# Input projection of a hybrid decoder layer: order of loads and of the norm's sums of squares

**Trace summary.** The page is one execution under the profiler, slowest core; times in us unless marked ns, Lnnn a source line. Parts: engine busy times, 40 slices in busy tenths (PEclk is TensorE's granted clock), DMA queues, the critical chain, the costliest instruction groups (busy, mean ns, idle before and its releaser), DMA issues.

```text
span 1111.2 us, 20764 instructions; the slowest of 8 cores (1104.0 to 1111.2 us)
## 1 busy us (share of the span) xinstructions
PE 1032.3 (93%) x7560; PEld 596.3 (54%) x7560; DVE 650.2 (59%) x1119; ACT 564.2 (51%) x844; POOL 146.1 (13%) x167
## 2 busy tenths in 40 slices
PE   3898999889998858999999999999999999999995
PEld 1454567555655534655555555555555555555553
DVE  1363312468877746664565798888888887113324
ACT  3334454657665655536554476666666665012111
POOL 0000000000000000000000034444444435000000
PEclk9899999999999989999999999999999999999998
DMA  9585965723120939103000003222222224802324
GB/s 224 146 174 157 212 138 98 156 60 106 31 87 2 153 102 205 73 1 58 1 1 1 1 8 53 38 39 39 38 39 39 38 40 71 139 1 61 62 61 122
DMA packets 53603, 85.39 MB, mean 77 GB/s; under 512 B 28032, under 2 KB 41472, under 8 KB 51456
## 3 DMA queue, kind: packets, MB, share of 16 engines
q0 software_dynamic: 10320, 35.68, 19.7%
q1 hardware_dynamic: 43184, 48.39, 16.1%
HBM read 107.14 MB, written 12.58 MB: 108 GB/s over the span
## 4 chain that ended last, share of the span: by engine, by line
PE 81%; DVE 6%; DMA 5%; ACT 4%; issue 3%; DVEq 0%; ACTq 0%; POOL 0%; POOLq 0%; SPq 0%
PE psall L495 56%; PE psall L867 14%; PE psall L699 5%; PE psall L619 5%; DVE attnT L1268 3%; DMA w_in<-w_in 3%; DMA xs<-xb 1%; PE psall L593 1%; ACT rec L963 1%; DMA wdn<-w_down 1%; ACT rec L965 1%; PE psall L856 1%; DVE t L1225 1%; DVE p L1285 0%; ACT e_sb L980 0%
## 5 line engine op out<-in xcount | busy, mean ns | idle before, releaser
L495 PE MATMUL psall<-hf,wup 128*128 128x412 bf16 (+1 forms) x1760 | 308.3, 336 | 0.1
L495 PEld LDWEIGHTS psall<-hf,wup 128*128 128x128 bf16 x1760 | 170.4, 97 | 137.7 <-issue 0.4
L867 PE MATMUL psall<-act,wdn 128*128 128x410 bf16 (+1 forms) x880 | 158.9, 336 | 0.9 <-DMA wdn<-w_down 0.9
L1505 POOL TENSOR_TENSOR act<-tg,tv 128x410 bf16<-128x410 f32 (+1 forms) x110 | 116.3, 1058 | 313.0 <-ACT tg L1139 312.9
L867 PEld LDWEIGHTS psall<-act,wdn 128*128 128x128 bf16 x880 | 85.7, 97 | 68.8 <-issue 1.2
L1151 ACT ACTIVATE tv<-psall,vecs 128x410 f32<-128x410 f32 (+1 forms) x110 | 76.2, 692 | 64.4 <-PE psall L495 64.4
L1404 DVE SCALAR_TENSOR_TENSOR tv<-psall,vecs,tv 128x410 f32<-128x410 f32 (+1 forms) x110 | 70.7, 643 | 47.3 <-ACT tv L1151 47.3
L1151 ACT ACTIVATE tg<-psall,vecs 128x410 f32<-128x410 f32 (+1 forms) x110 | 76.1, 692 | 37.8 <-PE psall L495 37.8
L495 PE MATMUL psall<-hown,wb 128*128 128x410 bf16 (+1 forms) x480 | 91.8, 337 | 2.5 <-DVE convT L1233 1.6
L1425 DVE TENSOR_TENSOR xres<-psall,xres 128x410 f32<-128x410 f32 (+1 forms) x40 | 23.3, 583 | 118.3 <-PE psall L867 118.3
L1164 ACT ACTIVATE sqz<-xres 128x410 bf16<-128x410 f32 (+1 forms) x40 | 21.3, 543 | 132.4 <-DVE xres L1425 132.4
(11 more groups left out here) (132 smaller groups left out, 1370.7 us busy)
## 6 DMA issues: line engine op xcount, KB each, us to landing
wup<-w_up POOLq DMA_DIRECT2D x22, 512.0 KB, 6.1
xs<-xb SPq DMA_DIRECT2D x7, 1536.0 KB, 9.5
yT<-xres SPq DMA_DIRECT2D x16, 410.0 KB, 6.1
wdn<-w_down POOLq DMA_DIRECT2D x8, 704.0 KB, 15.1
xres<-xT SPq DMA_DIRECT2D x3, 1640.0 KB, 21.1
xs<-xb SPq DMA_DIRECT2D x4, 1024.0 KB, 7.1
vscr<-vst SPq DMA_DIRECT2D x32, 128.0 KB, 5.3
V<-vscr SPq DMA_DIRECT2D x8, 512.0 KB, 6.6
```

The costliest lines, as they stand in the source:

```text
L495: m = t.matmul(out, lhsT=lhsT, rhs=rhs, start=i == 0, stop=i == len(pairs) - 1)
L867: x = t.matmul(bank(b, n), lhsT=wdn3[oc][:, q, :], rhs=act_of(j, q)[:, 0:n], start=q == 0, stop=q == NPAIR - 1)
L1505: g.tensor_tensor(out=act_of(j, q)[:, 0:n], in0=tg[i % 3][:, 0:n], in1=tv[i % 3][:, 0:n], op=ALU.mult).then_inc(s_ab, 1)
```

**Old kernel.**

| what | value |
|---|---|
| median of 3 executions | 1115.73 us (1114.71, 1115.73, 1290.55) |
| the profiled execution: time, span of the slowest core | 1112.73 us, 1111.2 us |
| spans of the eight cores | 1104.0 to 1111.2 us |
| TensorE (matmul) busy over the span | 1032.3 us (93%) |
| VectorE, ScalarE busy | 650.2 us (59%), 564.2 us (51%) |
| chain that ended last, by engine | TensorE 81%, VectorE 6%, DMA 5%, ScalarE 4%, issue 3% |
| stage of the input projection | from the start to about 204 us |

**Task.**

```python
def rms_norm(x, g):
    xf = x.astype(jnp.float32)
    y = xf * lax.rsqrt(jnp.mean(xf * xf, axis=-1, keepdims=True) + EPS)
    return (y * g.astype(jnp.float32)).astype(x.dtype)

def hybrid_mixer(h, ...):              # h = rms_norm(x, g_mix), 1024 wide
    proj = h @ w_in                    # q, k, v (512 columns each), and three gates
    ...
# memory: mem_n = rms_norm(mem, g_mem); k = mem_n @ w_xk; v = mem_n @ w_xv
```

**Patch.**

- The K weights are asked for right behind the V weights, without waiting for them to land; x of the third block and of the fourth then wait for the K weights.
- x has three buffers in place of two (the third lies where the first value tiles of the attention come later), so a load waits for the norm three places back.
- "st" takes 2 chunks in place of 8: VectorE first adds the squares of chunks 4 to 7 to those of chunks 0 to 3, then chunks 2 and 3 to 0 and 1, in place, in bf16.
- In the context blocks "st" stands behind all V groups (before: behind the first two); c4 also squares o0's x, ahead of c5.
- The memory's norm moves from o0 to o1, its projections M from o1 to o4 to o2 to o5, its weights and the attention's tables are asked for later, the Q weights one block earlier.

```diff
--- before.py
+++ after.py
@@ -105,7 +105,7 @@
     G_V, G_K, G_Q = 0, 1, 2
     W_COL = {G_V: 2, G_K: 1, G_Q: 0}
     w_in3 = [v3(sb(f"w_in{g}", (33984, 42176, 107840)[g], 8 * 512, BF16), 8) for g in range(3)]
-    xs = [sb(f"xs{i}", 153088 + 12416 * i, 8 * MAXN) for i in range(2)]
+    xs = [sb(f"xs{i}", (153088, 165504, 134656)[i], 8 * MAXN) for i in range(3)]
     hN = [sb(f"hN{i}", 177920 + 6144 * i, 8 * 384, BF16) for i in range(2)]
     hown3 = v3(sb("hown", 75008, 8 * NH, BF16), 8)
     vst = [sb(f"vst{i}", 191808 + 1024 * i, 512, BF16) for i in range(NVST)]
@@ -175,7 +175,7 @@
         return vecs[:, c:c + 1]
 
 
-    d_vecs, d_x = sem("d_vecs"), [sem(f"d_x{i}") for i in range(2)]
+    d_vecs, d_x = sem("d_vecs"), [sem(f"d_x{i}") for i in range(3)]
     d_win = [sem(f"d_win{g}") for g in range(3)]
     d_wb = [sem(f"d_wb{i}") for i in range(2)]
     d_wm = [sem(f"d_wm{i}") for i in range(2)]
@@ -192,7 +192,7 @@
     s_ones = sem("s_ones")
     s_warm = sem("warm_act")
     s_sq1, s_st1, s_ln1, s_rs1 = sem("sq1_act"), sem("stat1_pe"), sem("ln1_act"), sem("rstd1_act")
-    s_h1 = sem("h1_dve")
+    s_sm1, s_h1 = sem("sqsum1_dve"), sem("h1_dve")
     s_pg1, s_ea1, s_ed1 = sem("proj_pe"), sem("projevac_act"), sem("projevac_dve")
     s_bg, s_c1, s_u1, s_k1, s_cv1, s_halo = (sem("bcx_pe"), sem("csb_act"), sem("u_dve"), sem("convtap_dve"), sem("conv_dve"),
                                              sem("halo_dve"))
@@ -222,14 +222,14 @@
     BL = [("c", i) + CTX[i] for i in range(len(CTX))] + [("o", i) + OWN[i] for i in range(len(OWN))]
     NB, NC = len(BL), len(CTX)
 
-    NL = list(range(NC + 1)) + ["m"] + list(range(NC + 1, NB))
+    NL = list(range(NC + 2)) + ["m"] + list(range(NC + 2, NB))
     norm_no = {k: a + 1 for a, k in enumerate(NL)}
 
     def xin(k):
 
         a = norm_no[k] - 1
         n = 256 if k == "m" else BL[k][3]
-        return xs[a % 2][:, 0:8 * n], d_x[a % 2], 16 * (a // 2 + 1)
+        return xs[a % 3][:, 0:8 * n], d_x[a % 3], 16 * (a // 3 + 1)
 
     def normed3(k):
 
@@ -251,16 +251,20 @@
         kind, i, t0, n = BL[j]
         vs = [("V", t_) for t_ in tiles_of(j)]
         ks = [("K", oc) for oc in range(4)]
+        norm = lambda k: [("st", k), ("ln", k), ("h", k)]
         if kind == "c":
-            return [("sq", j + 1)] + vs[0:2] + [("st", j + 1), ("ln", j + 1), ("h", j + 1)] + vs[2:] + ks
+            ahead = [("sq", NC)] if j == NC - 2 else []
+            own = [] if j == NC - 1 else [("sq", j + 1)]
+            return own + vs + norm(j + 1) + ks[0:2] + ahead + ks[2:]
         qs = [("Q", oc) for oc in range(4)]
         if i == 0:
-            return ([("sq", "m")] + vs + [("st", "m"), ("ln", "m"), ("h", "m")] + [("sq", j + 1)] + ks
-                    + [("st", j + 1), ("ln", j + 1), ("h", j + 1)] + qs)
+            return [("sq", j + 1)] + vs + norm(j + 1) + ks + qs
+        if i == 1:
+            return [("sq", "m")] + vs + norm("m") + [("sq", j + 1)] + ks + norm(j + 1) + qs
+        m = [("M", 2 * (i - 2) + k) for k in range(2)]
         if j == NB - 1:
-            return vs + ks + qs
-        m = [("M", 2 * (i - 1) + k) for k in range(2)]
-        return [("sq", j + 1)] + vs + [("st", j + 1), ("ln", j + 1)] + m[0:1] + ks + [("h", j + 1)] + qs + m[1:2]
+            return vs + m[0:1] + ks + m[1:2] + qs
+        return [("sq", j + 1)] + vs + m[0:1] + norm(j + 1)[0:2] + ks + [("h", j + 1)] + m[1:2] + qs
 
     orders = [order_of(j) for j in range(NB)]
 
@@ -504,9 +508,9 @@
 
         def stat1(k):
             n = 256 if k == "m" else BL[k][3]
-            pe.wait_ge(s_sq1, norm_no[k])
+            pe.wait_ge(s_sm1, 2 * norm_no[k])
             b = bank_no["st", k]
-            sums(b, normed3(k), 8, n, s_st1)
+            sums(b, normed3(k), 2, n, s_st1)
             free[b] = (s_ln1, norm_no[k])
 
         def group(j, what, k):
@@ -1233,11 +1237,21 @@
             v.tensor_tensor(out=convT3[:, oc, t0 + l0 - E0:t0 + n - E0], in0=t1[:, l0:n],
                             in1=bank(F_BANK[(bcx_no["B", oc, j] - 1) % 2], n - l0, l0), op=ALU.mult).then_inc(s_cv1, 1)
 
+        def sqsum(k):
+            m, n3 = norm_no[k], normed3(k)
+            dve.wait_ge(s_sq1, m)
+            v.tensor_tensor(out=n3[:, 0:4, :], in0=n3[:, 0:4, :], in1=n3[:, 4:8, :], op=ALU.add).then_inc(s_sm1, 1)
+            dve.wait_ge(s_sm1, 2 * m - 1)
+            v.tensor_tensor(out=n3[:, 0:2, :], in0=n3[:, 0:2, :], in1=n3[:, 2:4, :], op=ALU.add).then_inc(s_sm1, 1)
+
+        sqsum(0)
         h_of(0)
         for j in range(NB):
             kind, i, t0, n = BL[j]
             for what, k in orders[j]:
-                if what == "h":
+                if what == "st":
+                    sqsum(k)
+                elif what == "h":
                     h_of(k)
                 elif what == "K" and ev_no[j, what, k][0] == "dve":
                     dve.wait_ge(s_pg1, pg_no[j, what, k])
@@ -1447,18 +1461,18 @@
 
         m_no = sorted((pg_no[key], key[2]) for key in pg_no if key[1] == "M")
         load_w(G_V)
-        pool.wait_ge(d_win[G_V], 16)
         load_w(G_K)
         for j in range(NB):
             for what, k in orders[j]:
                 if what == "h":
-                    if k == 3:
+                    if k == 2:
                         pool.wait_ge(s_h1, norm_no[k])
                         load_w(G_Q)
-                    if k == "m":
+                    if k == NC + 1:
+                        pool.wait_ge(s_h1, norm_no[k])
                         load_m(0)
                         load_m(1)
-                    if k == NC + 1:
+                    if k == NC + 3:
                         pool.wait_ge(s_h1, norm_no[k])
                         for hp in range(3):
                             g.dma_start(out=tab[hp], in_=tbh[:, 1536 * hp:1536 * hp + 1536]).then_inc(d_tab, 16)
@@ -1516,8 +1530,8 @@
 
         def load_x(k):
             out, d, at = xin(k)
-            if norm_no[k] > 2:
-                sp.wait_ge(s_h1, norm_no[k] - 2)
+            if norm_no[k] > 3:
+                sp.wait_ge(s_h1, norm_no[k] - 3)
             c0 = 0 if k == "m" else 8 * sum(BL[j][3] for j in range(k))
             src = memb if k == "m" else xb[:, c0:c0 + 8 * BL[k][3]]
             sy.dma_start(out=out, in_=src).then_inc(d, 16)
@@ -1542,17 +1556,20 @@
         sy.dma_start(out=vecs, in_=vecs_d[:, :]).then_inc(d_vecs, 16)
         sp.wait_ge(d_x[0], 16)
         load_x(1)
+        sp.wait_ge(d_win[G_K], 16)
         load_x(2)
+        load_x(3)
         for j in range(NB):
             for what, k in orders[j]:
-                if what == "h" and norm_no[k] + 2 <= len(NL):
-                    load_x(NL[norm_no[k] + 1])
+                if what == "h" and norm_no[k] + 3 <= len(NL):
+                    load_x(NL[norm_no[k] + 2])
                 elif what == "V":
                     sp.wait_ge(s_ea1, ev_no[j, what, k][1])
                     sy.dma_start(out=vscr3[128 * k:128 * k + 128], in_=v3(vst[k % NVST], 4)).then_inc(d_vst[k % NVST], 16)
             if j == NB - 2:
                 for i in range(NVST):
                     sp.wait_ge(d_vst[i], 16 * 2)
+                sp.wait_ge(s_h1, norm_no[NB - 2])
                 load_v16(0, 0)
 
         for i in range(NVST):
```

**Estimate beforehand.** TensorE was taken to bound the stage from the first keys on, weights before that. 5.5 + 6 - 2.5 + 5.5 - 2, and about nothing from the context sums, made 12.5 us: 1103 us, range 1095 to 1111.

**After the run.** Run time went down by 0.73%.

| | before | changed |
|---|---|---|
| median | 1115.47 us | 1107.02 us (1106.66 to 1107.45) |
| ratio | | 0.9927, 95% interval 0.9907 to 0.9946 |
| profiled execution | 1112.73 us | 1107.04 us |
| spans of the cores | 1104.0 to 1111.2 us, mean 1108.1 | 1102.9 to 1105.5 us, mean 1104.1 |
| TensorE busy, slowest core | 1032.3 us | 1023.8 us |

Executions in which the chip was disturbed, as one of 1290.55 us of the kernel before, are left out of the ratios and of what follows; without it the median before is 1115.2 us. The kernel is 8.2 us faster, 0.73%. That is the way that was forecast and two thirds of the size. The cores also stand closer together: in the profiled executions their spans differ by 2.6 us in place of 7.2, and the time is that of the slowest.

The account below looks back on a forecast made before the run.

Parts of the forecast that it names:

- The sums of squares: Every norm: two matmuls in place of 8 take about 0.37 us, not 1.46; 1.1 us less per 384-token norm, 0.75 for 256.
- the context blocks: Context blocks: the norm is no longer covered by K groups; 0.7 us of idling per block eats most of the gain.
- VectorE's price for the adds: The adds, at 0.67 ns an element, cost about 1.6 us of VectorE, mostly hidden.
- The start: First blocks: K weights land near 25, not 31.43; next norm about 31.4, not 37.5: 6 us gained, late third x returns 2.5.
- The rival in the forecast: Start: V and K weights share transfers, V lands 8 us later, third x later still; about 1119 us, chance 0.02 of slower.
- Ahead of o0: Before o0: idling of 3.34 and 1.64 us and half-speed matmuls; early square and third buffer remove about 5.5 us net.
- The own blocks: Own blocks: norms covered by K and Q, so six give about 5.5 us; adds queued in o1 idle TensorE some 2 us.
- the later stages as moved whole: Behind the input projection: later stages shift whole with the 12.5 us gained.

**Why the direction was right and the size was not.**

In what follows the stage of the input projection is told by its blocks of tokens in their order: c0 to c5 are the context's (values and keys), o0 to o5 the core's own (values, keys, queries).

**The main cause.** The kernel became 8.2 us faster (1115.2 to 1107.02 us, ratio 0.9927 with an interval of 0.9907 to 0.9946) by two parts, and without either of them nearly all of the gain is gone. The short sums: with sums of eight chunks put back in the changed kernel the ratio is 0.9992, and the stage ends at 204.3 in place of 197.4 us, 6.9 us that come off TensorE's path. The loads in the middle of the stage: with two x buffers and the Q and memory weights asked for as before, the ratio is 0.9989, c5 goes from 10.3 back to 14.3 us, and o3 takes 4 to 5 us more on two cores. With two x buffers alone the ratio is 0.9971, and the same loss in o3 comes from a memory weight that lands late. Against that stand the costs of the new order: without the short sums, but with the new loads, c1 to c4 take 3.4 us (49.7 against 46.3) and o1 to o5 1.9 us (88.7 against 86.8) more than before; 0.87 of the 1.9 is the memory's sums, which were moved from o0 into o1. Short sums and new order cancel in these blocks to within 0.1 us. What is left on the clock is won ahead of c1 (0.9, which may be chance), in c5 (3.2) and in o0 (2.0 us, of which 0.87 is that move). Some 3 of the 8.2 us come in because the late transfers had struck the cores unequally and the time is that of the slowest core; the stages behind give 2.0 us back.

**The sums of squares: right in size, and right that the context blocks keep none of it.** The prediction took 1.1 us per norm of 384 tokens, and said that the norm would then be uncovered by 0.7 us in each context block. The traces show 0.98 us from the start of the sums to the next group (1.30 to 0.32 or 0.33), and a wait of 1.00 us for the norm; c1 to c4 take 46.3 us before and after. The prediction told of the two as a trade in the new order; it did not ask what the adds do in the old one. Put on the kernel before by themselves, with its orders and loads, the adds and short sums gain nothing (ratio 1.0008, 0.9997 to 1.0019): behind two V groups TensorE waits 1.44 us for the adds. Moving the sums behind all V groups is what gives the adds time, and uncovers the norm. One is the price of the other.

**VectorE's price for the adds: right.** The estimate was 1.6 us for the two; they took 0.96 and 0.56 us for 1536 and 768 elements per partition. The difference, 0.40 us for 768 elements, is 0.52 ns an element. The Trainium skill, page "VectorE: DVE Perf Modes", section "The perf-mode tier table (the rule you actually need)", gives a bf16 tensor_tensor from SBUF 1224 ns for 2048 elements. The trace agrees: 0.52 ns an element over 2048 make 1.07 us, and with the 0.16 us that are left of the 0.96 us for 1536 elements an estimate of 1.23 us.

**The start: the step that failed most.** The prediction said that K weights asked for early would land near 25 us and let c1 start 6 us sooner, of which a late third x would take 2.5 back: 3.5 us net. The weights came nearly so: the third x (that of c2), which waits for them to land, was asked for at 25.7 to 27.8 us on the cores. But the prediction counted the second x (that of c1) as landed at 20.16 us as before. This x runs beside the weights: on the mean of the cores it landed at 25.4 us, against 20.3 before, and with the start's loads put back at 19.5 to 20.9. On the slowest core, asked for at 8.62 us, it landed at 26.66, and the chain square, adds, sums, logarithm, exponential, norm ended at 37.9 us, no sooner than the keys. The wait was moved from the weights to x. The third x then held nothing up: its square started at 38.03 us behind a wait for TensorE. c1 starts at 37.0 us on average, against 37.9 before; with the start's loads put back in the changed kernel it starts at 36.8 us, and in the kernels that start as before it is 36.8 to 37.9, in the others 36.6 to 37.6. So even the 0.9 us is not owed to the new start, and may be chance. The rival in the forecast, that V and K weights together would make V 8 us late, did not come: the first V group began at 17.7 us on the mean, against 17.5 before; the load that became late was x. The Trainium skill, page "DMA: Bandwidth & Descriptors", section "Issuing engines are not separate DMA queues", says that transfers begun by the scalar, sync or gpsimd engine run on the same 16 DMA engines and interleave. The traces agree: the x of SyncE landed 5.1 us later on the mean of the cores (20.3 to 25.4) when GpSimd's two weights were under way together.

**Ahead of o0: right in kind, a mean taken from one core.** The prediction took 5.5 us from the slowest core's waits of 3.34 and 1.64 us and what came of them. That core's c5 had taken 15.2 us, the others' 11.7 to 14.7; with the change all take 10.2 to 10.4. The mean gain in c5 is 3.2 us, the slowest core's about 5. Since the time is that of the slowest core, the closing of this spread counts too: spans of 1104.0 to 1111.2 us became 1102.9 to 1105.5. The prediction gave the credit to the early square and the third buffer. With two buffers alone c5 stayed at 10.3 us, and with the memory weights asked for early again alone it did too, while with both undone it took 14.3 us, though the early square was still there. So the square by itself does not give it, either of the two load changes suffices, and the third buffer's own worth is elsewhere, in o3, where without it a memory weight comes late on some cores and the kernel takes 1111.89 us.

**The own blocks: mis-sized.** The prediction had 5.5 us from six norms less 2 us of waiting in o1, 3.5 in all. Measured: 2.0 us in o0 and 0.0 in o1 to o5. The sums gave 4.9 us: 0.98 for each of three norms of 384 tokens, about 0.65 for each of three of 256. In o1 TensorE waited 1.78 us for the adds, which stood behind the memory's norm on VectorE, and 0.97 us for the norm of o2, 2.75 us together where 2 had been forecast. In o0 a price was left out: behind the wait of 2.80 us for its norm the V groups ran at half the clock on the slowest core, core 1. The busy times and granted clock of three stretches (start and end us, length, busy us of the engines, PEclk the granted clock as a share of full) show it:

```profile
core 1: us, PE busy (x) PEld busy (x) DVE busy (x) ACT busy (x) POOL busy (x), PEclk, DMA share, GB/s
92.00:94.70 2.70, 0.00 (x0) 0.00 (x1) 2.70 (x6) 0.60 (x1) 0.00 (x0) 1.00 0.00 0
94.70:98.20 3.50, 3.47 (x9) 1.27 (x10) 2.53 (x6) 0.00 (x0) 0.00 (x0) 0.51 0.35 112
98.20:101.90 3.70, 3.70 (x20) 1.67 (x19) 0.00 (x0) 1.23 (x3) 0.00 (x0) 1.00 0.97 348
```

TensorE does nothing for 2.7 us, runs then at 0.51 of its clock (1.2 GHz of 2.4) for 3.5 us, and at the full clock behind that. 24 V matmuls took 6.99 us, against 5.34 us at full clock in the block behind: 1.65 us. o0 took 15.9 us on two cores and 17.1 to 17.6 on six, so not all of them paid it; on the mean it is 1.1 us. A wait of 0.86 us ahead of o1 for ScalarE's copy of the queries, which the kernel before had, is gone. So 4.9 less 2.75 less 1.1 and 0.86 more make 1.9 us, which is the measured 2.0 to within 0.1.

**The sum.** Forecast: 3.5 (start), about 0 (context), 5.5 (ahead of o0), 3.5 (own blocks), 12.5 us. Measured in the stage: 0.9, 0.0, 3.2, 2.0, together 6.0 us on the mean of the cores; 8.2 us in the medians. Two terms that the forecast did not have stand between the two. First, it took the later stages as moved whole, but they took 2.0 us more: 906.6 us on average against 904.7. The attention right behind the stage, from the first convolution product to the first output projection, took 206.0 us against 203.8, at a granted clock of 0.970 against 0.975 on the mean of the cores, though its code is the same. With eight-chunk sums put back it took 203.3 us, at 0.975, and in the other five kernels 204.9 to 205.9, at 0.964 to 0.970. Why the clock is lower there behind the short sums, and whether that is all of the 2.0 us, stays open. Second, the slowest core came closer to the mean of the eight: over all executions it stands 1.5 us above it in the changed kernel, and 4.9 and 4.2 us in the kernel before on the two chips of the experiments. That is some 3 us of the 8.2. It goes with the loads: with eight-chunk sums but the new loads the distance is 2.5 us, with the loads in the middle as before 4.1, with two buffers alone 4.6.

**What to carry to other kernels.**

When a wait for one transfer is to be shortened, list the transfers that run beside it and say which of them will land later, and what chain hangs on that one; here the keys' weights came sooner, x 5.1 us later, and the block behind began at about the same time (37.0 us against 37.9). A step that is made shorter on the busiest engine by giving work to another one needs a place in the order where that work is done in time; look up what the step's old place had covered, for that is what its new place uncovers. And read a late transfer on every core, not on the slowest alone: a wait that differs from core to core is worth more to the maximum than to the mean, here some 3 us of 8.2.

**What the runs showed of the hardware that was not expected.**

The same wait of TensorE, 2.80 us ahead of o0's values in the changed kernel, cost 1.65 us of half clock behind it on core 1 and nothing on core 3. The first V groups of o0 in the changed kernel, from the timeline of core 3:

```profile
94.04 5.34 PE L499 MATMUL psall<-w_in,hown 128*128 128x512 bf16 x24 [2.80 <-DVE hown L1191]
```

These 24 matmuls took 6.99 us on core 1; on core 3 the granted clock stayed at 1.00. The Trainium skill, page "TensorE: Matmul & The Clock Gate", section "Part 1: The HAM clock gate (the "warmup" mystery)", says that an idle TensorE falls to 1.2 GHz and that activity brings it to 2.4 GHz; core 1 agrees, with 0.51 and 1.00, and core 3, which waited as long, shows no fall.

The same loads in the same order can be late on some cores and not on others: with two buffers for x in place of three, the memory weight of o3 came 3.28 us late on core 5, and on half of the cores o3 took 19.3 us, as with three buffers.
